# Recurrence opening: two mask products and one job's factors on GpSimd

### Which function is being tuned?

```python
def step(S, inp):
    r_t, w_t, k_t, v_t, kk_t, a_t = inp
    sa = jnp.einsum('bhvk,bhk->bhv', S, -kk_t)
    S = (S * w_t[:, :, None, :] + sa[..., None] * (kk_t * a_t)[:, :, None, :]
         + v_t[..., None] * k_t[:, :, None, :])
    y = jnp.einsum('bhvk,bhk->bhv', S, r_t) if emit else None
    return S, y
```

### What was edited?

For job 0 alone, ScalarE copies the raw key products out of PSUM (new line `mr_raw`), and GpSimd multiplies them in place by the mask. GpSimd also computes `own_factors(1)`, with the fused operation split in two. VectorE skips both. GpSimd does them ahead of its first `turn_inverse`. The two pairs of semaphores of the last stage's banks are now taken from a list of spent ones.

```diff
+                if n == 0:
+                    for x in range(2):
+                        a.wait_ge(ev['mr_mm'], mr_count(0, x + 1))
+                        S.copy(MR[:, x, :, 0], ps[:, 2 * x:2 * x + 2, :].rearrange("p b (c t) -> p (b c) t", c=4))\
+                            .then_inc(ev['mr_raw'], 1)
                 gate_copies(n, "own")
                 key_values(n)
...
+        def own_factors_by(eng, E, step, n):
+            s, hf, q, i, b = job(n)
+            kk, bt = kk_of[q][:, hf * HF:hf * HF + HF], BT[:, b]
+            eng.wait_ge(ev['dec_in'], 2 * n + 2)
+            if E is G:
+                E.tensor_scalar(AR[:, b, :, 0], AR[:, b, :, 0], -1.0, None, ALU.mult).then_inc(step.sem, step.up(eng))
+                eng.wait_ge(step.sem, step.now(eng))
+                E.tensor_tensor(AR[:, b, :, 0], AR[:, b, :, 0], kk, ALU.mult).then_inc(step.sem, step.up(eng))
+            else:
+                E.scalar_tensor_tensor(AR[:, b, :, 0], kk, -1.0, AR[:, b, :, 0], ALU.mult, ALU.mult)\
+                    .then_inc(step.sem, step.up(eng))
+            eng.wait_ge(ev['kd_in'], n + 1)
+            E.tensor_tensor(bt, bt, kk, ALU.mult).then_inc(step.sem, step.up(eng))
+            eng.wait_ge(step.sem, step.now(eng))
+            E.tensor_tensor(bt, bt, tC, ALU.mult).then_inc(ev['ab_ready'], 1)
+
+        def first_masks(g):
+            for x in range(2):
+                g.wait_ge(ev['mr_raw'], x + 1)
+                G.tensor_tensor(MR[:, x, :, 0], MR[:, x, :, 0], over(C('causal', 2, 2 * P)[:, direction(0, x), 0:P], 8, P), ALU.mult)\
+                    .then_inc(ev['mr_in'], 1)
 
         def rw_pool(g):
...
+            first_masks(g)
+            own_factors_by(g, G, pool_step, 1)
             for n in range(JOBS):
                 turn_inverse(n)
...
             def own_factors(n):
-                s, hf, q, i, b = job(n)
-                f = slice(hf * HF, hf * HF + HF)
-                kk, bt = kk_of[q][:, f], BT[:, b]
-                v.wait_ge(ev['dec_in'], 2 * n + 2)
-                V.scalar_tensor_tensor(AR[:, b, :, 0], kk, -1.0, AR[:, b, :, 0], ALU.mult, ALU.mult)\
-                    .then_inc(dve_step.sem, dve_step.up(v))
-                v.wait_ge(ev['kd_in'], n + 1)
-                step(V.tensor_tensor(bt, bt, kk, ALU.mult))
-                V.tensor_tensor(bt, bt, tC, ALU.mult).then_inc(ev['ab_ready'], 1)
+                if n != 1:
+                    own_factors_by(v, V, dve_step, n)
...
             def key_products(n):
...
-                for x in range(2):
+                for x in range(2 if n else 0):
...
-        bo = Banks("out2")
+        bo = Banks("out2", again)
```

More of the change, by code:

```diff
@@ L1647, in build_program @@
             "sig_in a_in dec_in kd_in ab_ready kt_ready r_ready p_in pk_out pk_in subst yt_in y_out unpacked unpacked_own unpacked_rest "
-            "tok_in mr_in tr_in g_in z5_in x5_in z6_in fin_in zero5 zero6 u0_in u_in s_in sr_in y_in "
+            "tok_in mr_raw mr_in tr_in g_in z5_in x5_in z6_in fin_in zero5 zero6 u0_in u_in s_in sr_in y_in "
             "v_mm v_in sq_in ss_mm root_in inv_in kkb_mm kk_in ones_in").split()}
```

### What does the profiler show before the change?

One profiled execution on the slowest core, in us unless ns is written; L12 is line 12 of the kernel. 1 busy time (PEld: TensorE's weight loads), 2 busy tenths in 40 slices (PEclk: granted clock), 3 DMA queues, 4 the chain that ended last, 5 costly groups with the idle time before them and its releaser, 6 DMA issues.

```text
span 3364.7 us, 57700 instructions
## 1 busy us (share of the span) xinstructions
PE 3267.8 (97%) x24954; PEld 2906.6 (86%) x24954; DVE 2104.9 (63%) x2828; ACT 583.1 (17%) x1146; POOL 228.4 (7%) x185
## 2 busy tenths in 40 slices
PE   6999999998999899999999999999999999999999
PEld 2488875556888879999899999999989998899988
DVE  3187575436767837565766666744468985379872
ACT  1111011233434321000100000000020133100150
POOL 0022000000001010000000000000007000061000
PEclk8999999998989999999999999999999999999999
DMA  8766765323323254444344444445444453444534
GB/s 354 304 246 224 260 260 211 127 75 102 87 71 82 63 221 152 173 178 163 138 175 162 168 169 170 167 180 184 176 151 159 164 185 120 147 166 151 201 112 138
DMA packets 147260, 566.61 MB, mean 168 GB/s; under 512 B 59120, under 2 KB 65040, under 8 KB 92160
## 3 DMA queue, kind: packets, MB, share of 16 engines
q1 hardware_dynamic: 107200, 454.60, 37.9%
q10 hardware_dynamic: 39856, 108.99, 8.9%
HBM read 543.38 MB, written 17.33 MB: 167 GB/s over the span
## 4 chain that ended last, share of the span: by engine, by line
PE 88%; DVE 7%; DMA 3%; ACT 2%; issue 1%; ACTq 0%; DVEq 0%; SPq 0%
PE ps L3060 15%; PE ps L3503 12%; PE ps L3125 8%; PE ps L2495 7%; PE ps L979 6%; PE ps L489 5%; PE ps L4089 5%; PE ps L1954 2%; PE ps L2831 2%; PE ps L635 2%; PE ps L1255 2%; DVE arena L3829 2%; PE ps L1261 2%; DMA ring<-in_weights 1%; PE ps L1249 1%; PE ps L4075 1%
## 5 line engine op out<-in xcount | busy, mean ns | idle before, releaser
L3503 PE MATMUL ps<-arena 128*128 128x128 f32 x2816 | 321.8, 275 | 0.0
L3503 PEld LDWEIGHTS ps<-arena 128*128 128x128 f32 x2816 | 318.0, 192 | 0.0
L3060 PE MATMUL ps<-arena 128*128 128x128 f32 x2560 | 292.4, 275 | 0.0
L3060 PEld LDWEIGHTS ps<-arena 128*128 128x128 f32 x2560 | 289.1, 192 | 0.0
L3503 PE MATMUL ps<-arena,ring 128*128 128x128 f32 x2112 | 243.7, 275 | 3.6 <-DVE arena L3560 3.6
L3503 PEld LDWEIGHTS ps<-arena,ring 128*128 128x128 f32 x2112 | 239.8, 192 | 5.1 <-DVE arena L3560 4.0
L3060 PE MATMUL ps<-arena,ring 128*128 128x128 f32 x1920 | 220.9, 275 | 0.0
L3060 PEld LDWEIGHTS ps<-arena,ring 128*128 128x128 f32 x1920 | 217.7, 192 | 0.1
L489 PE MATMUL ps<-arena,ring 128*128 128x256 f32 (+1 forms) x960 | 211.0, 380 | 1.5 <-ACT arena L3451 1.5
L489 PEld LDWEIGHTS ps<-arena,ring 128*128 128x128 f32 x960 | 181.7, 190 | 30.0 <-issue 3.2
L858 DVE SCALAR_TENSOR_TENSOR arena<-arena,small 128x1024 f32<-128x1024 f32 x120 | 171.3, 1427 | 31.9 <-DMA arena<-in_ada_late 22.2
(11 more groups left out here) (576 smaller groups left out, 5273.3 us busy)
## 6 DMA issues: line engine op xcount, KB each, us to landing
ring<-in_weights SPq DMA_DIRECT2D x402, 1024.0 KB, 4.8
arena<-in_ada_late ACTq DMA_DIRECT2D x128, 512.0 KB, 4.9
arena<-in_gates SPq DMA_DIRECT2D x56, 256.0 KB, 3.5
arena<-in_front ACTq DMA_DIRECT2D x8, 1024.0 KB, 13.7
arena<-in_x ACTq DMA_DIRECT2D x2, 2048.0 KB, 13.4
arena<-decays ACTq DMA_DIRECT2D x4, 1024.0 KB, 6.6
keep_g<-arena SPq DMA_DIRECT2D x14, 256.0 KB, 2.0
arena<-keep_h SPq DMA_DIRECT2D x3, 1024.0 KB, 8.2
```

What stands on the lines that cost most here:

```text
L3060: mm = M.matmul(o, w[:, k], x(k), start=(k == 0), stop=(k == HD - 1))
L3503: mm = M.matmul(o, w[:, n], x(n), start=(n == 0), stop=(n == HD - 1))
```

### How long did it take before?

| what | value |
|---|---|
| median of 3 runs | 3363.36 us (3357.3 to 3371.16) |
| profiled execution, its time / its span | 3366.48 us / 3364.7 us |
| TensorE busy | 3267.8 us (97%) |
| VectorE busy | 2104.9 us (63%) |
| ScalarE busy | 583.1 us (17%) |
| GpSimd busy | 228.4 us (7%) |
| granted TensorE clock, 811 to 817.46 us | 0.93 |
| granted TensorE clock, 817.46 to 838 us | 0.69 |
| granted TensorE clock, 1010 to 1060 us | 1.00 |

### Did it help?

Change in run time: +0.29%.

The kernel became slower: 3372.21 us against 3360.92 us before (medians of 7 runs each; the three runs of the table of before are among its seven), a ratio of 1.0029 with a 95% interval of 1.0019 to 1.0039, about 10 us. One of the seven executions of the changed kernel, 6594.18 us at a mean granted clock of 0.499, counts in that median but not in the ratio; the profile shown here is of the changed kernel run again (ratio 1.0026, 1.0015 to 1.0038, 10 runs).

The account below looks back on a forecast made before the run. TensorE bounds the kernel (97% busy). Line 1933 ends some 9.5 us earlier, at most 5.4 us are left at the first merge, and 2.5 us survive: 3361 us, between 3352 and 3369.

Parts of the forecast that it names:

- a gain of 2.5 us: Whole kernel: 2.5 us of the earlier end of line 1933 survive, and the rest of the kernel, bound by TensorE, keeps them.
- the end of job 0's substitution does not move, nor the chain behind it: Job 0, VectorE: substitution ends as before; turning copy, stores and unpacking, issued from 821.29 us on, do not move either.
- The 2.64 us that the forecast took for a product on GpSimd: Job 0, GpSimd: each of the five products moved there takes 2.64 us.
- GpSimd's own time: Job 0: five products and 1.9 us for the negation, about 15 us, from near 799.7 to near 815, before turning at 816.29.
- The gain on TensorE: Job 0, line 1933: follows the gate pieces directly at about 811.2, at full clock, and ends some 9.5 us earlier.
- given back: First merge, 830.41 us before: needs data put at about 825, at most 5.4 us left; idle time moves ahead of it.
- Job 1's substitution: Job 1, VectorE: starts at 840.65 us on the arrival of its blocks and may come only 1 to 2 us earlier.
- The strongest way to a slower time: GpSimd not done at 816.29, or VectorE's short steps slowed: turning copy and merge some 4 us later, kernel 3367 us.
- The clock: Rival in the experiments: loss comes from TensorE's longer idle stretch ahead of the first merge and lower clock behind; no chance given.

### Why was the prediction wrong?

The forecast was 3361 us (range 3352 to 3369), a gain of 2.5 us. Measured were 3372.21 us, about 10 us of loss.

The step that failed: the forecast held that the end of job 0's substitution does not move, nor the chain behind it. The substitution is the chain of some 60 short VectorE steps that solves job 0's blocks row by row, and the work moved to GpSimd runs beside it. **The main cause: each operation that GpSimd does on SBUF data beside the substitution holds one VectorE step up, a product until it ends, 1.7 to 2.1 us each, the negation for 0.7 us, 10.25 us in all (31.79 instead of 21.54 us), and the rest of job 0 waits for the end of the substitution.** The six long steps add up to 2.06 + 2.07 + 1.10 + 2.47 + 2.44 + 2.44 = 12.58 us, where steps of their sizes take 2.33 us; the difference is the whole growth.

With only the masks on GpSimd the substitution grew by 3.48 us, with only the factors by 6.84 us, and with fills with zeros in place of all six operations by nothing. The changed kernel and the one with fills differ only in what GpSimd does there and in the zeros that it leaves; job 0, counted from the start of the substitution to the next job's first transpose on TensorE, is 9.12 us longer than before in the first and 1.55 us shorter in the second, a difference of 10.67 us, and 10.26 of them are the substitution (31.79 against 21.53 us). The kernels' times go the same way: ratios to before of 1.0026 for the change run again, 1.0018 with the factors alone, 1.0005 with the masks alone, 0.9996 with the fills.

So GpSimd's being busy, or writing, does no harm here; the operations that read SBUF do. What VectorE reads counts as well: in the kernel before, four masks that take one input from PSUM (1071.43 us, 4.66 us) have a copy and a product of GpSimd beside them nearly all the time, and take 1.17 us each, as elsewhere.

The Trainium skill says this in advance: "SBUF — State Buffer", section "Who interferes with whom", has a VectorE instruction with two inputs in SBUF contend with a GpSimd instruction that reads SBUF, not with one that only writes it, and one of the two then blocks fully. The trace agrees for the products and the fills: steps that read two SBUF tiles took 2.44 us in place of 0.40 beside products, and 0.40 us beside fills. A full block by the negation is not shown: its record is 2.91 us long, and the step beside it was held for 0.7.

The trace of before held the sign, hidden in a mean. The 2.64 us that the forecast took for a product on GpSimd is the mean of four products. Three of them ran beside masks that take one input from PSUM, and took 2.38 or 2.39 us. The fourth met VectorE products with both inputs in SBUF: it took 3.40 us, and the VectorE product that started beside it took 2.61 instead of 1.23. VectorE, then GpSimd, in the kernel before:

```profile
977.52 2.61 DVE L2313 TENSOR_TENSOR arena<-arena 128x1024 f32<-128x1024 f32 x1 [0.69 <-ACT arena L2158]
...
975.65 3.40 POOL L2263 TENSOR_TENSOR ring<-ring,arena 128x1024 f32<-128x1024 f32 x1 [4.12 <-ACT arena L2149]
...
1026.01 2.38 POOL L2263 TENSOR_TENSOR ring<-ring,arena 128x1024 f32<-128x1024 f32 x1 [2.11 <-ACT arena L2149]
```

The copy that turns job 0's solved blocks could not show it: it ran beside masks that read PSUM, and those took 2.34 us with it and (972.81 us, job 3) 2.36 us without.

Point by point:

- **GpSimd's own time was sized well, in part by luck.** 15 us from about 799.7 to 815 were forecast: five products at 2.64 us and 1.9 us for the negation, a figure that no row gave. The operations run from 803.76 to 818.14, 14.4 us, with products of 2.06 to 2.52 us and a negation of 2.91 us, so that two misses cancel. They ended 11.5 us before GpSimd turned the solved blocks, so the queue on GpSimd was not what delayed it.
- **The gain on TensorE came as described.** The 32 products of line 1933, which waited 6.26 us for the masks before, start without a wait, take 3.68 instead of 7.06 us, and end 8.8 us sooner, counted from the start of the substitution (21.04 instead of 29.83 us); 9.5 us were forecast.
- **Nearly all of it is given back, also as described, even without blocking.** The forecast moved the idle time to just ahead of the first merge on TensorE, which waits for the solved blocks. With fills in place of GpSimd's operations this merge comes 30.46 us after the start of the substitution (825.38 - 794.92) instead of 35.72 (830.41 - 794.69): 5.26 us sooner, where at most 5.4 were forecast. Of that, 1.55 us are left at the end of job 0, after a wait of 1.29 us for gate weights and after the gate products behind the idle time took 3.62 instead of 1.99 us. Job 1's substitution starts 1.45 us sooner; 1 to 2 were forecast. In the kernel's time this is inside the noise (0.9996, 0.9981 to 1.0011); 2.5 us were forecast.
- **The strongest way to a slower time was named, but priced too low.** It held "VectorE's short steps slowed by it" possible, at 4 us and 3367 us. If each operation stops one step for as long as it lasts, the forecast's own 15 us less six steps of 0.4 us give about 12.7 us; measured were 10.25, the negation holding its step for 0.7 us only. Against that stand the 5.26 us by which the merge could come sooner: 10.25 - 5.26 = 4.99 us, and the first merge came 4.93 us later than before (40.65 instead of 35.72 us after the start).
- **The clock was a part, not the cause.** The other 4.19 us of job 0's loss lie behind the first merge. There, after 16.04 us of idle time, TensorE waits 1.44 us for gate weights, and the same eight gate products take 3.75 instead of 1.99 us, at a granted clock of 0.50 (1.2 GHz) from 841.79 to 845.50 us, where before had 1.00. The kernel with fills pays nearly the same there, 3.71 us, with 3.62 us for the eight, and is not clearly slower than before: the merge that comes 5.26 us sooner pays for it. In the changed kernel the longer substitution has used that up.

### What carries over to other kernels?

Before work goes to GpSimd beside a chain of short dependent VectorE steps, ask what each side reads: if the steps read two tiles of SBUF and GpSimd reads SBUF, the chain grows by most of what GpSimd's operations take (here by 10.25 us for 14.4), so the work is not free but done in VectorE's time, at GpSimd's speed (2.06 to 2.52 us for a product that takes VectorE 1.22). Beside VectorE work that takes an input from PSUM, or with fills, nothing was lost here. And look at the single operations behind a mean: one of the four products behind the 2.64 us showed the price. Last, a wait that is moved off one instruction is worth only what the next wait leaves: of 6.3 us idle and 3.4 us of slow products, 1.55 us were left, even undisturbed.

### What did the runs show of the hardware?

The blocking goes both ways. In the kernel before, a GpSimd product that met VectorE products with two inputs in SBUF took 3.40 us, and 2.38 to 2.39 us elsewhere. With only the masks on GpSimd, VectorE does the second job's factors just behind the substitution, beside GpSimd's turning copy; VectorE and then GpSimd, from the timeline of that run:

```profile
820.75 1.21 DVE L2273 SCALAR_TENSOR_TENSOR ring<-arena,ring 128x1024 f32<-128x1024 f32 x1
821.88 1.21 DVE L2276 TENSOR_TENSOR arena<-arena 128x1024 f32<-128x1024 f32 x1
823.13 2.67 DVE L2278 TENSOR_TENSOR arena<-arena 128x1024 f32<-128x1024 f32 x1
...
820.90 3.98 POOL L2309 COPY arena<-arena 64x1024 f32<-64x1024 f32 x1 [16.10 <-DVE arena L2403]
```

The copy that turns the solved blocks, 1.96 us before, starts 0.15 us after VectorE's first product and takes 3.98 us. VectorE's second product keeps its 1.21 us although the copy's record had begun; the third takes 2.67 instead of 1.22 us. It looks as if the copy got through only there, and held VectorE in its turn; the trace shows the durations, not who held what.

It counts: in that kernel the unpacking that follows the copy was issued 31.97 us after the start of the substitution, 5.37 us later than before, which is the 3.48 us of the longer substitution and some 2 us of the longer copy.

The negation, which reads one tile, has a record of 2.78 to 2.91 us, but the step beside it took only 1.05 to 1.10 us, and the steps after that ran at full speed: its hold on VectorE is shorter than its record.
